# Gate and up projections of a ConvFFN by Strassen's algorithm: seven block products in place of eight

## The chip, the cores and the metric

One core of a Trainium2 chip runs the whole decoder layer as one program. The metric is device time in microseconds (us) of that core. The engines named here are PE (TensorE: matmuls, with PEld for its weight loads), DVE (VectorE), ACT (ScalarE), POOL (GpSimd) and SP (the queue that issues the DMAs).

## The reference, cut to what matters

The layer ends with a gated ConvFFN on 2,048 prompt tokens and 8 sample tokens (2,056 in all), width 1,024, inner width 2,816:

```python
hn = rms_norm(x, g_pre_ffn)
gate, ffn_buf = causal_conv(hn @ w_gate, ffn_buf, ffn_conv_w)   # width 3
x = x + rms_norm((silu(gate) * (hn @ w_up)) @ w_down, g_post_ffn)
```

The change is in `hn @ w_gate` and `hn @ w_up`. All of it is float32.

## The kernel before, in words

The program runs stages one after the other: norm and token-major projection (`np`), feature-major projection (`fp`), index (`ix`), scan (`sn`), attention (`at`), mixer output and cross-attention (`mc`), the FFN's gate and up projections (`fu`, `stage_ffn_up`) and its down projection (`fd`, `stage_ffn_down`). Each stage has one block per engine. An engine works through its own instructions in the order written and waits on semaphores; no scheduler moves anything.

A float32 product is made of float32r matmuls: a value is split into a rounded high part and the rest, and `split_matmul` (L149 to L156) issues high x high, high x low and low x high for each of the eight 128-row pieces of the depth.

`stage_ffn_up` loops over 22 tiles of 128 inner features. Per tile, SP loads 1 MB of gate and up weights into one of two buffers (`fu_w`, L2939); POOL makes the high parts (L2993) and the low parts (L2995) of a whole tile at a time; PE runs five token chunks (four of 412, one of 408), each for gate and for up, 24 matmuls apiece: 240 per tile, 5,280 in the stage. ACT copies the ten PSUM banks out (L3009); then DVE does the causal convolution over all 2,056 tokens (L3048 to L3053), ACT the SiLU (L3013), DVE the product with up (L3058), and SP stores the tile to `scratch_act` (L2945). The moving operand, `hn`, is split once at the start (ACT L3019, DVE L3037) and stays on chip.

After the last tile, SP waits for all matmuls and begins to load the down projection's weights and activations into the space of `hn` (`DownFirst`, L3068). `stage_ffn_down` has 17 token tiles; its first tile waits for weights as ACT and DVE split them (L3211, L3245).

Of the kernel before, what the change touches and what calls it, by code (L numbers as in the profile page):

```python
# [27 lines left out]
P = 128  # L28
# [3 lines left out]
NB = 8  # L32
# [2877 lines left out]
def stage_ffn_up(nc, A, hn_all, hn_lo, F):  # L2910


    with Scope(nc, "fu") as s:
        G = KT * P
        w, w_lo = s.sb_twin("w", [P, 2, 2 * G])
        extra = s.sb("extra", [P, FT, FFN_EXTRA])
        raw = s.sb("raw", [P, 2 + NTOK])
        up = s.sb("up", [P, NTOK])
        w_hi = s.sb("w_hi", [P, 2, 2 * G], F32R)
        one = s.sb("one", [P, 1])  # L2920
        hn_hi = s.sb("hn_hi", [P, KT, NPAD], F32R)
# [12 lines left out]
        with nc.Block() as block:
            @block.sync
            def _(sp):
                def load(i):
                    wait(sp, c_mm, 2 * NCH * (i.t - 1))
                    sp.dma_start(w[:, i.u], A["w_gu"][i.t]).then_inc(c_w[i.u], 16)  # L2939

                def store(i):
# [12 lines left out]
                sp.wait_ge(c_mm, 2 * NCH * FT)
                sp.wait_ge(c_store, 16 * (FT - 2))
                F.load_w(sp, A, 0)
                F.load_a(sp, A, 0)
                F.load_w(sp, A, 1)
                F.load_w(sp, A, 2)
                F.load_w(sp, A, 3)  # L2960
                store(Turn(FT // 2 - 1, 1))
                sp.wait_ge(c_store, 16 * FT)
                sp.wait_ge(c_tail, 16 * FT)
# [482 lines left out]
```

## Time and profile before

| | us |
|---|---|
| median of 3 runs | 4138.53 (4112.81 to 4142.03) |
| span of the profiled execution | 4109.2; no other time of it is given |
| PE busy in the span | 3789.1 (92%) |
| DVE, ACT, POOL busy | 1947.1, 1667.5, 622.2 |
| `fu` stage, first work to the next stage's first | 2551.9 to 3571.9: 1020.0 |
| matmuls of `fu`, first to last start | 2561.0 to 3550.7 |
| matmuls of `fd`, first start | 3577.3 |

Times in the rows are counted from the span's start. A matmul's own duration reaches from its start to a modelled end and overlaps the next one; the distance between two starts is what PE pays for one. Busy shares are of a whole span or window, so a stage is read from its own window.

### The profile page before, as it was taken

Reading aid. Unit: us, or ns where it says so; the run is one execution under the profiler, and the core shown is the slowest. Engines: PE = TensorE matmul, PEld = TensorE weight load, DVE = VectorE, ACT = ScalarE, POOL = GpSimd, SP = SyncE. Lnnn points to the kernel's source line nnn. Section 1 sums busy time; section 2 is a strip of 40 time slices with the busy share of each in tenths; the row PEclk is TensorE's granted clock in tenths of the full one; section 3 lists DMA queues with packets and bytes.
Section 4 is the critical chain, followed back from the end, with each engine's and each line's share of the span. In section 5 each row is a group of like instructions: output and inputs, shape, how many; then the busy total and the mean of one; then the engine's idle time right before and its main releaser. Section 6 shows DMA issues by size and latency. Waiting matters only on the chain. (4 is left out here: it accounts for less than half of the span.)

```text
span 4109.2 us, 53978 instructions
## 1 busy us (share of the span) xinstructions
PE 3789.1 (92%) x20439; PEld 3231.6 (79%) x20439; DVE 1947.1 (47%) x3131; ACT 1667.5 (41%) x2860; POOL 622.2 (15%) x395
## 2 busy tenths in 40 slices
PE   8999999696888888699799997999999999799999
PEld 7889999444877877588555555999999999777777
DVE  3235541695898888698377544211211221321111
ACT  5532122596999999465322333111111111311111
POOL 0012221002344443000023000121121112000000
PEclk9999999776999999799999997999999999899999
DMA  3221224501111111510344321111111111422222
GB/s 116 93 72 64 77 92 174 122 8 43 43 34 39 46 35 35 136 45 27 130 134 121 121 73 54 40 46 42 42 63 42 42 62 43 164 80 86 85 73 66
DMA packets 200902, 299.18 MB, mean 73 GB/s; under 512 B 27868, under 2 KB 160660, under 8 KB 188284
## 3 DMA queue, kind: packets, MB, share of 16 engines
q1 hardware_dynamic: 198380, 296.69, 22.2%
q8 instruction: 109, 1.79, 0.2%
q14 instruction: 77, 0.63, 0.0%
q10 hardware_dynamic: 2336, 0.07, 0.0%
HBM read 193.96 MB, written 103.47 MB: 72 GB/s over the span
## 5 line engine op out<-in xcount | busy, mean ns | idle before, releaser
L1830 ACT ACTIVATE sn_junk<-sc_score,sl_nfb 128x768 bf16<-128x768 f32 (+11 forms) x384 | 551.1, 1438 | 1.2 <-DVE sl_nfb L1810 0.9
L3048 DVE TENSOR_SCALAR fu_acc<-fu_raw,fu_extra 128x2048 f32<-128x2048 f32 x22 | 28.3, 1286 | 746.2 <-ACT fu_up L3009 746.2
L156 PE MATMUL fu_p_g<-fu_hn_hi,fu_w_hi 128*128 128x412 f32 (+1 forms) x880 | 307.4, 349 | 11.4 <-DVE fu_w_lo L3041 11.4
L156 PE MATMUL fu_p_g<-fu_hn_hi,fu_w_lo 128*128 128x412 f32 (+1 forms) x880 | 309.6, 352 | 0.0
L156 PE MATMUL fu_p_u<-fu_hn_hi,fu_w_lo 128*128 128x412 f32 (+1 forms) x880 | 308.7, 351 | 0.0
L156 PE MATMUL fu_p_g<-all_hn_lo,fu_w_hi 128*128 128x412 f32 (+1 forms) x880 | 308.2, 350 | 0.0
L156 PE MATMUL fu_p_u<-all_hn_lo,fu_w_hi 128*128 128x412 f32 (+1 forms) x880 | 306.9, 349 | 0.0
L156 PE MATMUL fu_p_u<-fu_hn_hi,fu_w_hi 128*128 128x412 f32 (+1 forms) x880 | 306.2, 348 | 0.0
L156 PE MATMUL fp_p_o<-fp_hn_hi,h_w_hi 128*128 128x412 f32 (+1 forms) x840 | 294.6, 351 | 8.8 <-DVE h_hn_lo L464 8.8
L3172 PE MATMUL fd_p_o<-fd_w_hi,fd_a_hi 128*128 128x512 f32 x680 | 271.9, 400 | 26.2 <-DVE all_hn_lo L3245 26.2
L156 PE MATMUL fp_p_o<-fp_hn_hi,h_w_lo 128*128 128x412 f32 (+1 forms) x840 | 293.8, 350 | 0.0
L156 PE MATMUL fp_p_o<-h_hn_lo,h_w_hi 128*128 128x412 f32 (+1 forms) x840 | 293.3, 349 | 0.0
L2711 PE MATMUL mc_p_mix<-wt_w_out,mc_mix 128*128 128x512 f32 x544 | 256.3, 612 | 24.4 <-DMA wt_w_out<-in_w_out 10.1
L3174 PE MATMUL fd_p_o<-fd_w_hi,all_hn_lo 128*128 128x512 f32 x680 | 265.2, 390 | 0.0
L2711 PEld LDWEIGHTS mc_p_mix<-wt_w_out,mc_mix 128*128 128x128 f32 x544 | 100.0, 194 | 136.1 <-issue 129.2
L3009 ACT ACTIVATE fu_up<-fu_p_u 128x412 f32<-128x412 f32 (+1 forms) x110 | 56.5, 514 | 352.0 <-PE fu_p_u L156 352.0
L434 ACT ACTIVATE fp_raw<-fp_p_o 128x412 f32<-128x412 f32 (+1 forms) x105 | 53.8, 512 | 353.0 <-PE fp_p_o L156 288.8
L3009 ACT ACTIVATE fu_raw<-fu_p_g 128x412 f32<-128x412 f32 (+1 forms) x110 | 56.7, 515 | 332.6 <-PE fu_p_g L156 280.3
L2993 POOL TENSOR_TENSOR fu_w_hi<-fu_w,fu_one 128x2048 fp32r<-128x2048 f32 x21 | 75.6, 3601 | 762.6 <-DMA fu_w<-in_w_gu 738.9
L156 PEld LDWEIGHTS fu_p_g<-fu_hn_hi,fu_w_hi 128*128 128x128 f32 x880 | 166.1, 189 | 12.1 <-DVE fu_w_lo L3041 11.8
L3172 PEld LDWEIGHTS fd_p_o<-fd_w_hi,fd_a_hi 128*128 128x128 f32 x680 | 128.1, 188 | 56.3 <-issue 30.3
L156 PEld LDWEIGHTS fu_p_g<-all_hn_lo,fu_w_hi 128*128 128x128 f32 x880 | 166.1, 189 | 1.9
(496 smaller groups left out, 8739.3 us busy)
## 6 DMA issues: line engine op xcount, KB each, us to landing
scratch_act<-fu_acc SPq DMA_DIRECT2D x22, 1088.0 KB, 4.9
fu_w<-in_w_gu SPq DMA_DIRECT2D x22, 1024.0 KB, 6.8
all_hn<-scratch_act SPq DMA_DIRECT2D x34, 640.0 KB, 4.6
scratch_conv<-fp_acc SPq DMA_DIRECT2D x14, 1028.0 KB, 3.9
scratch_halves<-fp_acc_lo SPq DMA_DIRECT2D x14, 1024.0 KB, 7.4
h_w<-in_w_fm SPq DMA_DIRECT2D x21, 512.0 KB, 3.6
scratch_tm<-h_out SPq DMA_DIRECT2D x17, 524.0 KB, 2.9
np_x<-in_x SPq DMA_DIRECT2D x17, 512.0 KB, 3.8
```

The lines of the kernel that those rows point to most:

```text
L156: last = pe.matmul(out, a, b, start=k == 0, stop=k == n - 1)
L434: act.activation(raw[:, i.u, 3 + at:3 + at + n], ps[:, c, 0:n], ACT.Copy).then_inc(c_raw, 1)
L1830: act.activation(self.junk[0:p, j % 2, 0:w], src, ACT.Sign, bias=self.nfb[0:p, n:n + 1].bitcast(F32), accum_out=self.cnt[0:p, n:n + 1]).th ...
L2711: last = pe.matmul(p_mix[:, c], mix[:, t % 2, k], wo[:, k, bass.ts(c, CHUNK)], start=k == 0, stop=k == KT - 1)
L2993: pool.tensor_tensor(hi, a, one[:].broadcast_to([P, 2 * G]), ALU.mult).then_inc(c_split, 1)
L3009: act.activation(dst, bank[:, 0:n], ACT.Copy).then_inc(c_cp, 1)
L3048: dve.tensor_scalar(a, raw[:, 2:2 + SEQ], taps(i.t, 2), None, ALU.mult)
L3172: pe.matmul(ps[:, t % 2, c], a_hi[:, j % RING, i], w_hi[u][:, i, n], start=f == 0, stop=False)
L3174: last = pe.matmul(ps[:, t % 2, c], a_lo[:, j % RING, i], w_hi[u][:, i, n], start=False, stop=False)
```

## The change

The depth (eight pieces) and a span of tokens are each cut in halves, and gate and up stand as the two halves of the output. That is a 2 x 2 by 2 x 2 block product, which Strassen's algorithm (in Winograd's form) makes of seven products instead of eight. Three token spans, of 2 x 384, 2 x 384 and 2 x 260 tokens, are gone through one after the other, each over all 22 feature tiles: 66 units. A unit has 7 products of 12 matmuls (384 or 260 columns wide), so 84 matmuls: 5,544 in the stage.

Weights are loaded anew in each span (66 loads of 1 MB), and so are their splits: per unit DVE makes three sums of 512-element quarters and a fourth in place (`combine`), ACT seven high parts (`high`), POOL seven low parts (`low`), through a ring of four. After the products DVE adds the seven PSUM banks together (`add_...`, seven adds) and ACT copies the first one. The two-token history that the convolution needs from the span before is carried in `tail`. At the start of each span, seven moving operands of 1,536 (1,040) elements a partition are made and split: ACT the high parts, DVE the four sums and three low parts, POOL four low parts. The loops are written out in full where the kernel before had hardware loops. Early in the third span, SP issues the first 8.1 MB of the down projection's loads at once (`begin`); the kernel before issued part of them after the last matmul and the rest in the next stage.

The core of the diff (the new lines of the stage; the old ones stand in the kernel above):

```diff
+class Halves:
+    SPANS = [(0, 384), (768, 384), (1536, 260)]
+    A11, A12, A21, A22 = range(4)
+    S2, S1, S3 = range(3)
+    ORDER = 7
+    RING = 4
+    @staticmethod
+    def tokens(p, half):
+        at, n = Halves.SPANS[p]
+        return slice(at + half * n, at + half * n + n)
-def stage_ffn_up(nc, A, hn_all, hn_lo, F):
+def stage_ffn_up(nc, A, hn, F):
...
+        val, v_lo = s.sb_twin("v", [P, O, HK, H])
+        v_hi = s.sb("v_hi", [P, O, HK, H], F32R)
+        w = s.sb("w", [P, 2, 4, G])
+        sums = s.sb("sums", [P, 3, G])
+        w_hi, w_lo = s.sb("w_hi", [P, RING, G], F32R), s.sb("w_lo", [P, RING, G], F32R)
...
+        raw = s.sb("raw", [P, 2, 2 + 2 * H])
+        up = s.sb("up", [P, 2 * H])
+        acc = s.sb("acc", [P, 2 * H])
+        ps = [s.ps(f"m{o}", [P, CHUNK]) for o in range(O)]
+        unit = lambda i: (i // FT, i % FT, i % 2)
+        opens = lambda i: i % FT == 0
+        closes = lambda i: (i + 1) % FT == 0 and i + 1 < UNITS
...
                 def load(i):
+                    if i < UNITS:
+                        wait(sp, c_lo, O * (i - 1))
+                        sp.dma_start(w[:, i % 2], A["w_gu"][i % FT].rearrange("p (a n) -> p a n", n=G)
+                                     ).then_inc(c_w[i % 2], 16)
                 def store(i):
...
+                for i in range(UNITS):
+                    load(i + 2)
+                    if i == UNITS - FT + 2:
+                        sp.wait_ge(c_vdve, 3 * len(Halves.SPANS))
+                        sp.wait_ge(c_vpool, 4 * len(Halves.SPANS))
+                        F.begin(sp, A)
+                    store(i)
...
+                def product(i, o):
+                    n, j = span(i)[1], O * i + o
+                    pe.wait_ge(c_lo, j + 1)
+                    a_hi, a_lo = w_hi[:, j % RING], w_lo[:, j % RING]
+                    split_matmul(pe, ps[o][:, 0:n], [(a_hi[:, bass.ts(k, P)], a_lo[:, bass.ts(k, P)], v_hi[:, o, k, 0:n],
+                                                      v_lo[:, o, k, 0:n]) for k in range(HK)]).then_inc(c_prod, 1)
+                for i in range(UNITS):
+                    p, f, u = unit(i)
+                    before = 7 * (i - 1)
+                    if opens(i):
+                        pe.wait_ge(c_vdve, 3 * p + 1)
+                    wait(pe, c_ea, i)
+                    product(i, 0)
+                    if opens(i):
+                        pe.wait_ge(c_vdve, 3 * p + 2)
+                    wait(pe, c_ed, before + 2)
+                    product(i, 1)
+                    if opens(i):
+                        pe.wait_ge(c_vpool, 4 * p + 2)
+                    product(i, 2)
...
+                def low(j):
+                    pool.wait_ge(c_hi, j + 1)
+                    pool.tensor_tensor(w_lo[:, j % RING], factor(j // O, j % O), w_hi[:, j % RING].bitcast(F32),
+                                       ALU.subtract).then_inc(c_lo, 1)
+                def moving_low(p, o):
+                    n = Halves.SPANS[p][1]
+                    pool.wait_ge(c_vhi, O * p + vhi_at[o] + 1)
+                    pool.tensor_tensor(v_lo[:, o, :, 0:n], val[:, o, :, 0:n], v_hi[:, o, :, 0:n].bitcast(F32),
+                                       ALU.subtract).then_inc(c_vpool, 1)
+                for j in range(O * UNITS):
+                    low(j)
+                    i, o = divmod(j, O)
+                    p = i // FT
+                    if opens(i):
+                        if o == 3:
+                            pool.wait_ge(c_tsum, 4 * p + 2)
+                            moving_low(p, 3)
+                            pool.wait_ge(c_tsum, 4 * p + 3)
+                            moving_low(p, 2)
+                        if o == 4:
+                            moving_low(p, 4)
+                        if o == 5:
+                            moving_low(p, 5)
...
+                def high(j):
+                    if not 0 <= j < O * UNITS:
+                        return
+                    i, o = divmod(j, O)
+                    act.wait_ge(c_w[i % 2], 16 * (i // 2 + 1))
+                    if o in (2, 3, 4, 6):
+                        act.wait_ge(c_sum, 4 * i + {4: 1, 2: 2, 3: 3, 6: 4}[o])
+                    wait(act, c_prod, j - RING + 1)
+                    act.activation(w_hi[:, j % RING], factor(i, o), ACT.Copy).then_inc(c_hi, 1)
...
+                for i in range(-1, UNITS):
+                    p = (i + 1) // FT
+                    if i >= 0:
+                        carry_in(i)
+                        first(i)
+                        if opens(i):
+                            moving_high(p, 6)
+                    high(O * i + 4)
+                    if closes(i):
+                        moving_high(p, 0)
+                    high(O * i + 5)
+                    if closes(i):
+                        moving_high(p, 1)
+                    if i >= 1:
+                        carry_out(i - 1)
+                        silu(i - 1)
+                    high(O * i + 6)
+                    high(O * i + 7)
+                    high(O * i + 8)
+                    if closes(i):
+                        moving_high(p, 3)
+                    high(O * i + 9)
+                    if closes(i):
+                        moving_high(p, 2)
+                        moving_high(p, 5)
+                    high(O * i + 10)
+                    if closes(i):
+                        moving_high(p, 4)
...
+                def add(i, o, src, dst):
+                    n = span(i)[1]
+                    dve.wait_ge(c_prod, O * i + o + 1)
+                    dve.tensor_tensor(dst, ps[o][:, 0:n], src, ALU.add).then_inc(c_ed, 1)
...
+                def combine(i):
+                    u, m = i % 2, 4 * i
+                    a11, a12, a21, a22 = (w[:, u, q] for q in range(4))
+                    s2, s1, s3 = (sums[:, q] for q in range(3))
+                    dve.wait_ge(c_w[u], 16 * (i // 2 + 1))
+                    wait(dve, c_lo, O * i)
+                    dve.tensor_tensor(s3, a11, a21, ALU.subtract).then_inc(c_sum, 1)
+                    dve.wait_ge(c_sum, m + 1)
+                    dve.tensor_tensor(s2, a22, s3, ALU.subtract).then_inc(c_sum, 1)
+                    dve.tensor_tensor(s1, a21, a22, ALU.add).then_inc(c_sum, 1)
+                    dve.wait_ge(c_sum, m + 3)
+                    dve.tensor_tensor(a21, a12, s2, ALU.subtract).then_inc(c_sum, 1)
...
+                for i in range(-1, UNITS):
+                    p = (i + 1) // FT
+                    if i >= 0:
+                        add_2_6(i)
+                    if i >= 1:
+                        mul(i - 1)
+                    if i >= 0 and opens(i):
+                        moving_low(p, 6, 1, 1)
+                    if closes(i):
+                        moving_low(p, 0, 0, 0)
+                        moving_low(p, 1, 1, 0)
+                    if i + 1 < UNITS:
+                        combine(i + 1)
+                    if i >= 0:
+                        add_7_5(i)
+                    if closes(i):
+                        moving_sum(p, 3, quarter(p, 0, 1), quarter(p, 0, 0))
+                    if i >= 0:
+                        add_4(i)
+                    if closes(i):
+                        n = Halves.SPANS[p][1]
+                        dve.wait_ge(c_tsum, 4 * p + 1)
+                        moving_sum(p, 2, quarter(p, 1, 1), val[:, 3, :, 0:n])
+                        dve.wait_ge(c_tsum, 4 * p + 2)
+                        moving_sum(p, 5, quarter(p, 1, 0), val[:, 2, :, 0:n])
+                    if i >= 0:
+                        add_3(i)
+                    if closes(i):
+                        moving_sum(p, 4, quarter(p, 1, 1), quarter(p, 0, 1))
+                    if i >= 0:
+                        conv(i)
+                mul(UNITS - 1)
...
+    def begin(self, sp, A):
+        for g in range(4):
+            self.load_w(sp, A, g)
+        for j in range(2):
+            self.load_a(sp, A, j)
+        sp.dma_start(self.w_rest, A["w_down"][:, self.S:FT]).then_inc(self.c_rest, 16)
+        sp.dma_start(self.x, A["x2"][0]).then_inc(self.c_x, 16)
```

On POOL, where the stage begins (one piece of the difference: `-` the loop over tiles of the kernel before, with 2,048 elements an instruction, `-L90` its counter; `+` the first unit of the first span; `fu_one` is a column of ones, `fu_v` the moving operand, `fu_sums` the weight sums):

```order
-L2993 TENSOR_TENSOR fu_w_hi<-fu_w,fu_one 128x2048
-L2994 ISA
-L2995 TENSOR_TENSOR fu_w_lo<-fu_w,fu_w_hi 128x2048
-L90 REGISTER_ALU
-L90 COMPARE_AND_BRANCH
-L2934 UNCONDITIONAL_BRANCH
+L3036 UNCONDITIONAL_BRANCH
+L3040 TENSOR_TENSOR fu_w_lo<-fu_w,fu_w_hi 128x512 x2
+L3040 TENSOR_TENSOR fu_w_lo<-fu_sums,fu_w_hi 128x512 x2
+L3046 TENSOR_TENSOR fu_v_lo<-fu_v,fu_v_hi 128x1536 x2
+L3040 TENSOR_TENSOR fu_w_lo<-fu_sums,fu_w_hi 128x512
+L3046 TENSOR_TENSOR fu_v_lo<-fu_v,fu_v_hi 128x1536
```

Both operands of each of these lie in SBUF. The weights' high parts are now ACT's, and POOL has 462 low parts of weights and 12 of the moving operand.

On DVE, the kernel before does this once a tile, in the 45 us of the tile's matmuls:

```order
L3048 TENSOR_SCALAR fu_acc<-fu_raw,fu_extra 128x2048
L3049 TENSOR_SCALAR fu_acc<-fu_raw,fu_extra 128x8
L3052 SCALAR_TENSOR_TENSOR fu_acc<-fu_raw,fu_extra,fu_acc 128x2048
L3053 SCALAR_TENSOR_TENSOR fu_acc<-fu_extra,fu_acc 128x8
L3052 SCALAR_TENSOR_TENSOR fu_acc<-fu_raw,fu_extra,fu_acc 128x2048
L3053 SCALAR_TENSOR_TENSOR fu_acc<-fu_extra,fu_acc 128x8
L3058 TENSOR_TENSOR fu_acc<-fu_acc,fu_up 128x2056
```

With the change it does this in each unit, from the product with up of the unit before to the convolution of its own (`fu_p_m0` to `fu_p_m6` are the seven PSUM banks, `fu_sums` the weight sums):

```order
L3229 TENSOR_TENSOR fu_acc<-fu_acc,fu_up 128x768
L3185 TENSOR_TENSOR fu_sums<-fu_w 128x512
L3187 TENSOR_TENSOR fu_sums<-fu_w,fu_sums 128x512
L3188 TENSOR_TENSOR fu_sums<-fu_w 128x512
L3190 TENSOR_TENSOR fu_w<-fu_w,fu_sums 128x512
L3149 TENSOR_TENSOR fu_u3<-fu_p_m4,fu_raw 128x384
L3149 TENSOR_TENSOR fu_up<-fu_p_m3,fu_u3 128x384
L3149 TENSOR_TENSOR fu_raw<-fu_p_m3,fu_raw 128x384
L3149 TENSOR_TENSOR fu_up<-fu_p_m5,fu_u3 128x384
L3149 TENSOR_TENSOR fu_raw<-fu_p_m6,fu_raw 128x384
L3217 TENSOR_SCALAR fu_acc<-fu_raw,fu_extra 128x768
L3219 SCALAR_TENSOR_TENSOR fu_acc<-fu_raw,fu_extra,fu_acc 128x768 x2
```

The four weight sums (L3185 to L3190), the convolution and the product with up read SBUF alone; the adds (L3149; two more, of banks 2 and 1, stand ahead of L3229) read PSUM and SBUF.

On ACT, one unit with the change reads as follows (the kernel before has ten PSUM copies and the SiLU there):

```order
L3074 ACTIVATE fu_w_hi<-fu_w 128x512 x3
L3074 ACTIVATE fu_w_hi<-fu_sums 128x512 x2
L3089 ACTIVATE fu_raw<-fu_p_m 128x384
L3074 ACTIVATE fu_w_hi<-fu_sums 128x512
L3074 ACTIVATE fu_w_hi<-fu_w 128x512
L3103 ACTIVATE fu_tail<-fu_raw 128x2
L3108 ACTIVATE fu_acc<-fu_acc 128x768
```

The last two of these rows wait for DVE's convolution, and the high part of a unit's seventh factor, the first of the three at the top, stands behind them.

## Rows read from the trace of the kernel before

**Rows 1.** Busy time by stretch: window, length, PE, PEld, DVE, ACT, POOL, clock, DMA share, GB/s.

```profile
2800.00:3000.00 200.00, 200.00 (x1071) 199.03 (x1070) 34.82 (x28) 31.35 (x51) 41.11 (x10) 1.00 0.15 54
3550.00:3577.00 27.00, 1.06 (x6) 0.72 (x4) 11.28 (x10) 7.53 (x7) 0.00 (x0) 0.62 0.84 310
```

**Rows 2.** Instructions of L156: count, duration min/median/max, first and last start, forms.

```profile
L156 PE MATMUL fu_p_g<-fu_hn_hi,fu_w_hi x880: 342/349/712, 2561.0 to 3545.9; 128*128 128x412 f32 x154, 128*128 128x408 f32 x22
...
L156 PE MATMUL fu_p_u<-fu_hn_hi,fu_w_lo x880: 345/350/375, 2568.4 to 3550.7; 128*128 128x412 f32 x154, 128*128 128x408 f32 x22
```

**Rows 3.** Timeline of the FFN-up stage's ends: start, duration, engine, line [idle before].

```profile
2551.92 2.95 ACT L3019 ACTIVATE fu_hn_hi<-all_hn 128x3296 fp32r<-128x3296 f32 x1 [5.19 <-PEq L137]
...
3562.87 0.35 SPq L2945 DMA_DIRECT2D scratch_act<-fu_acc  x1
3571.89 0.39 SPq L3095 DMA_DIRECT2D all_hn<-scratch_act  x1
```

**Rows 4.** Timeline of PE in attention, float32r matmuls of 256 and 384 columns.

```profile
1755.30 0.28 PE L2001 MATMUL at_p_l<-at_k,at_q_hi 128*128 128x256 f32 x1
1755.42 0.29 PE L2002 MATMUL at_p_l<-at_k,at_q_lo 128*128 128x256 f32 x1
...
1829.81 0.33 PE L2001 MATMUL at_p_l<-at_k,at_q_hi 128*128 128x384 f32 x1
1829.98 0.34 PE L2002 MATMUL at_p_l<-at_k,at_q_lo 128*128 128x384 f32 x1
```

**Rows 5.** Timeline of DVE and POOL in the feature-major projection, one tile.

```profile
354.28 2.54 POOL L164 TENSOR_TENSOR h_w_hi<-h_w,h_one 128x1024 fp32r<-128x1024 f32 x1 [17.30 <-DMA h_w<-in_w_fm]
356.90 2.39 POOL L166 TENSOR_TENSOR h_w_lo<-h_w,h_w_hi 128x1024 fp32r<-128x1024 f32 x1
...
354.99 1.86 DVE L478 SCALAR_TENSOR_TENSOR fp_acc<-fp_extra,fp_acc 128x8 f32<-128x8 f32 x1
356.99 4.45 DVE L477 SCALAR_TENSOR_TENSOR fp_acc<-fp_raw,fp_extra,fp_acc 128x2048 f32<-128x2048 f32 x1
...
361.71 2.35 DVE L477 SCALAR_TENSOR_TENSOR fp_acc<-fp_raw,fp_extra,fp_acc 128x2048 f32<-128x2048 f32 x1
```

**Rows 6.** Timeline of DVE and POOL in the mixer stage.

```profile
2111.30 1.21 DVE L2515 TENSOR_TENSOR all_hn<-mc_p_t,wt_g_pre_ffn 128x1024 f32<-128x1024 f32 x1
2112.43 2.44 DVE L2465 TENSOR_TENSOR mc_x<-mc_x,mc_yh 128x1024 f32<-128x1024 f32 x1
...
2111.44 2.35 POOL L629 TENSOR_TENSOR all_hn<-all_hn 128x1024 f32<-128x1024 f32 x1
```

**Rows 7.** Groups by line and form: count, busy us, mean ns of one, idle before.

```profile
L2995 POOL TENSOR_TENSOR fu_w_lo<-fu_w,fu_w_hi 128x2048 fp32r<-128x2048 f32 x21 | 97.2, 4629 | 1.6
L850 POOL TENSOR_TENSOR sn_y<-sn_y,sn_xd 128x512 f32<-128x512 f32 x16 | 20.4, 1272 | 94.4 <-DVE sn_y L1146 94.4
L3052 DVE SCALAR_TENSOR_TENSOR fu_acc<-fu_raw,fu_extra,fu_acc 128x2048 f32<-128x2048 f32 x44 | 103.5, 2351 | 5.9 <-DVE fu_acc L3049 0.2
L1733 DVE SCALAR_TENSOR_TENSOR sc_score<-ix_rel,ix_ws,sc_score 128x512 f32<-128x512 f32 x196 | 136.2, 742 | 0.4 <-ACT ix_rel L1700 0.3
L3048 DVE TENSOR_SCALAR fu_acc<-fu_raw,fu_extra 128x2048 f32<-128x2048 f32 x22 | 28.3, 1286 | 746.2 <-ACT fu_up L3009 746.2
L1730 DVE TENSOR_SCALAR sc_score<-ix_rel,ix_ws 128x512 f32<-128x512 f32 x28 | 12.7, 479 | 4.6 <-ACT ix_rel L1700 4.5
L1016 DVE TENSOR_TENSOR sn_qk<-sn_qkv,sn_rn 128x512 f32<-128x512 f32 x16 | 10.9, 682 | 8.6 <-ACT sn_rn L902 8.6
L1005 DVE TENSOR_TENSOR sn_T<-sn_T,sn_p_la 128x512 f32<-128x512 f32 x80 | 54.5, 681 | 10.6 <-PE sn_p_la L1342 10.4
L3013 ACT ACTIVATE fu_acc<-fu_acc 128x2056 f32<-128x2056 f32 x22 | 42.3, 1922 | 151.5 <-DVE fu_acc L3053 151.5
L3211 ACT ACTIVATE fd_w_hi<-fd_w 128x1024 fp32r<-128x1024 f32 x10 | 9.6, 1044 | 0.0
```

**Rows 8.** DMA issues of the page: bytes each, median us from issue to landing.

```profile
fu_w<-in_w_gu SPq DMA_DIRECT2D x22, 1024.0 KB, 6.8
```

More of the change, by code:

```diff
@@ L2954, in _ @@
[L2954 to L2963, printed above, removed]
+                    p, f, u = unit(i)
+                    at, n = span(i)
+                    wide = NPAD - at if p == len(Halves.SPANS) - 1 else 2 * n
@@ new lines, in first, with carry_in @@
+                def first(i):
+                    n = span(i)[1]
+                    act.wait_ge(c_prod, O * i + 1)
+                    act.activation(raw[:, i % 2, 2:2 + n], ps[0][:, 0:n], ACT.Copy).then_inc(c_ea, 1)
+                def carry_in(i):
+                    p, f, u = unit(i)
+                    wait(act, c_conv, i - 1)
+                    if p:
+                        act.wait_ge(c_keep, i - FT + 1)
+                        act.activation(raw[:, u, 0:2], tail[:, f, 0:2], ACT.Copy)
@@ new lines, in carry_out @@
+                def carry_out(i):
+                    p, f, u = unit(i)
+                    end = 2 + 2 * span(i)[1]
+                    m = 2 + NB if p == len(Halves.SPANS) - 1 else 2
+                    act.wait_ge(c_conv, i + 1)
+                    act.activation(tail[:, f, 0:m], raw[:, u, end - m:end], ACT.Copy).then_inc(c_keep, 1)
+                def silu(i):
+                    act.wait_ge(c_conv, i + 1)
+                    m = 2 * span(i)[1]
+                    act.activation(acc[:, 0:m], acc[:, 0:m], ACT.Silu).then_inc(c_act, 1)
@@ L3043, in body @@
[L3043 to L3053 removed]
+                dve.memset(raw[:, :, 0:2], 0.0).then_inc(c_zero, 1)
@@ new lines, in conv @@
+                def conv(i):
+                    p, f, u = unit(i)
+                    link = Link(dve, c_dve, 2 * i)
+                    n = 2 * span(i)[1]
+                    end = p == len(Halves.SPANS) - 1
+                    m = n - NB if end else n
+                    dve.wait_ge(c_ed, 7 * i + 7)
+                    wait(dve, c_store, 16 * i)
+                    if end and opens(i):
+                        dve.memset(acc[:, n:NPAD - span(i)[0]], 0.0)
+                    a, b = acc[:, 0:m], acc[:, m:n]
+                    for j in (2, 1, 0):
+                        old = raw[:, u, 2 + m:2 + n] if j == 2 else extra[:, f, 4 + NB * j:4 + NB * (j + 1)]
+                        if j == 2:
+                            ins = dve.tensor_scalar(a, raw[:, u, j:j + m], taps(f, j), None, ALU.mult)
+                        else:
+                            ins = dve.scalar_tensor_tensor(a, raw[:, u, j:j + m], taps(f, j), a, ALU.mult, ALU.add)
+                        if end and j == 2:
+                            ins = dve.tensor_scalar(b, old, taps(f, j), None, ALU.mult)
+                        elif end:
+                            ins = dve.scalar_tensor_tensor(b, old, taps(f, j), b, ALU.mult, ALU.add)
```

207 lines of the change are left out of this document (92 added, 115 removed).

## The prediction

> **What bounds the kernel now.** I read the windows by stage first, then the groups by line and form, then the timelines of DVE and POOL in stages where both are busy at once, because the change puts work on both where the stage before had little.
>
> In the middle of the stage PE is busy for the whole window: 1,071 matmuls in 200.00 us are 186.7 ns each, at the full clock of 2.4 GHz (granted 1.00), while DVE, ACT and POOL do 34.82, 31.35 and 41.11 us of work [rows 1]. So PE bounds the stage. The matmuls run from 2561.0 to 3550.7 [rows 2], 990 us of the 1,020 between the stage's first work and the next stage's [rows 3]. The last store is issued at 3562.87 and the next stage begins at 3571.89 [rows 3].
>
> **What the change does to PE.** It has 5,544 matmuls for 5,280, but shorter ones. In attention, starts of 256-column float32r matmuls are 0.12 us apart and of 384-column ones 0.17 [rows 4]; between 0.12 and the 186.7 ns of about 411 columns a line gives 0.175 for 384 and 0.122 for 260. A unit of 84 is thus 14.7 us in the two wide spans and 10.2 in the third: 44 x 14.7 + 22 x 10.2 = 871 us, 119 less than 990. That gain is there only if the other engines deliver a unit in that time, so their price per unit is next.
>
> **Prices.** All are from one group of rows [rows 7]; between two sizes I take the straight line. POOL: 512 elements 1.27 us, 2,048 elements 4.63, so 2.19 ns each: 1.27, 3.51 and 2.43 for 512, 1,536 and 1,040. DVE with two inputs: 512 elements 0.68, and by the slope of the scalar-tensor-tensor rows (0.742 at 512, 2.351 at 2,048: 1.05 ns) 0.95 for 768, 0.69 for 520, 1.76 for 1,536, 1.24 for 1,040, 0.55 for 384, 0.42 for 260. A convolution tap is 1.01 (768) or 0.75 (520); its first instruction, 0.479 at 512 and 1.286 at 2,048, is 0.61 or 0.48. ACT, from 1.044 at 1,024 and 1.922 at 2,056 elements: 0.61 for 512, 0.82 for 768, 0.61 for 520, 0.17 for two.
>
> So per wide unit DVE has four sums (2.7), seven adds (3.9), a convolution (2.6) and a product with up (0.95): 10.2. POOL has seven low parts: 8.9. ACT has seven high parts, one copy, SiLU and carries: about 6. Each alone is below PE's 14.7. By busy shares the change gains; by what follows it does not.
>
> **DVE and POOL keep each other out.** In the feature-major projection a tap of 2,048 elements takes 2.35 us alone, and 4.45 when it begins 0.1 us behind a POOL instruction of 2.39 [rows 5]. It lost 2.10 of the 2.30 that POOL had left. There, too, an 8-element operation takes 1.86 when it starts within POOL's [rows 5]; it has no work to speak of, it waits. A sum of two SBUF operands takes 2.44 us in the mixer when it begins inside POOL's 2.35, while a DVE instruction of the same size with one operand in PSUM takes 1.21 beside the same POOL instruction [rows 6]. So an instruction of DVE on SBUF alone waits until POOL's current one ends, and the reverse; the adds on PSUM do not. What comes back, 0.2 us per blocked instruction, is its fixed part, done while it waits.
>
> The Trainium skill says so as a rule: page "SBUF — State Buffer", section "Who interferes with whom", has DVE and GpSimd share a port pair under an exclusive lock, which a DVE instruction with two SBUF inputs contends for and one with a single SBUF input does not. By that rule nothing at all is given back; the rows agree on who is locked out, and differ by 0.2 of 2.30.
>
> Locked work of a wide unit is POOL's 8.9 and DVE's sums, convolution and product, 6.3: 15.2, or 14.4 if four blocked instructions get 0.2 back each. In the third span it is 15.0 and 14.2, because the low parts and sums do not shrink with the tokens and the eight sample tokens add small instructions. So the pair alone is at PE's level in the wide spans and 4 us above it in the third.
>
> **The chain of a unit.** The order adds to it. DVE's sums open a unit: four at 0.68 with two POOL instructions thrust in between (2 x (1.27 - 0.2)): 4.9. Five of the adds follow, waiting for nothing of POOL: 2.75 (third span 2.1). The convolution, 2.63 with again two POOL instructions in between: 4.8 (third 4.7). Then ACT's carry, SiLU and the high part of the seventh factor, which stands behind SiLU on ACT: 0.17 + 0.82 + 0.61 = 1.6 (third 1.4). Then POOL's low part of it, 1.27. The next unit's sums overwrite that factor's quarter of the buffer pair and wait for that low part, so the circle closes; 0.2 for hand-overs. Sum: 4.9 + 2.75 + 4.8 + 1.6 + 1.27 + 0.2 = 15.5 us, in the third span 14.6. Two POOL instructions per stretch is what alternation gives; no row shows this loop. The bounds are none (11.2 and 10.3) and one more pair of waits (17.6 and 16.7). I take two, since POOL has seven to place in each unit and DVE's PSUM work covers only three of them (3.9 / 1.27).
>
> By the Trainium skill's rule above, the four insertions would cost 1.27 apiece, 0.8 us more in each of 63 units: 4,252 in place of the 4,202 to which the rows lead.
>
> **A span's opening.** PE can't start product after product before the moving operands are split. Locked work of POOL: 7 x 1.27 + 4 x 3.51 = 22.9; of DVE: 6.3 + 7 x 1.76 = 18.6; 41.5 together. In the third span four at 2.43 and seven at 1.24 make 33.3. The bounds: if half overlaps, 33 and 24; no more than the sum. I take the sum, as the instructions are long and what comes back is small beside them.
>
> **The sum.** 2 x (41.5 + 21 x 15.5) + 33.3 + 21 x 14.6 = 1,074; a lead-in of 2 us; 7 at the end for SiLU, the last product and a store of a third of the size, whose landing took 9.0 before [rows 3]. That is 1,083 for 1,020: **+63 us**, a span of 4,172 for 4,109.2. The median of the runs is 4,138.5, 29 above the profiled span; I add the difference to it: **4,202**.
>
> **What I cost at nothing.** Three times the weight loads, 66 of 1 MB: a load lands in 6.8 us [rows 8] and is asked for one unit, some 15 us, ahead; two buffers hide it. The early loads of the down projection: 8.1 MB at the 310 GB/s that the end of the stage moved [rows 1] is 26 us ahead of the next weights in the queues, against some 28 us that two units give; if the cover fails, up to 12 us once. The next stage's own start, 3571.89 to its first matmul at 3577.3, is a table load and splits and stays. Stores, 66 for 22, follow nothing that PE needs.
>
> **Rivals.**
> A, faster, the other side: the insertions do not cost. POOL's low parts fall beside DVE's PSUM adds and its waits, the loop is 11.2, PE bounds with 14.7 and 10.3, openings are 33, 33 and 24: 2 x (33 + 309) + 24 + 216 + 9 = 933, -87: 4,051. It decides where an ordinary unit averages less than 14.2 us ((1,020 - 9 - 116.3) / 63), insertions below some 3 us. For it: PSUM adds are 3.9 us of DVE's 10.2 and unaffected [rows 6]. Against it: the locked sum is 14.4 by itself. Chance 0.07.
> B, insertions cost half: 13.4 a loop, so PE's 14.7 in wide spans, 12.5 in the third, openings 37, 37, 28: 2 x (37 + 309) + 28 + 262 + 9 = 991, and 1,005 with 0.2 us of hand-over that PE waits for in each unit: -15, 4,124. For it: POOL runs ahead by up to a ring of four. Chance 0.19.
> C, one more pair of waits a unit: 17.6 and 16.7: +130 on 63 units, 4,334. For it: each engine's instruction may wait for every one of the other's, 11 a unit. Chance 0.06.
> D, PE's weight loads set the pace: they are busy 199.03 of 200.00 [rows 1], and if they stay at 0.187 us, a unit is 15.7 in every span, +95 with the openings: 4,233. Against it: the 256-column rows, 0.12 apart [rows 4]. Chance 0.03.
> The forecast has 0.65, its own range 4,165 to 4,260.
>
> **Range and chances.** About 1%, 41 us, is what a measurement of this kernel can tell from no change. Under 4,097 lies A and a little of B: 0.09. Above 4,180 lie the forecast for the most part, C and D: 0.67. Between them B and the forecast's lower end: 0.24. The range, 4,120 to 4,265, leaves out A, C and the lower half of B.
>
> **What would show it.** Right: PE idle in each unit, ended by POOL's low part; units 15 to 16 us apart in the wide spans and 14 to 15 in the third, where PE's work is 10.2; sums and taps of DVE well above 0.68 and 1.01; gaps of 20 us and more on PE where spans begin. Matmul starts of 0.175 and 0.122. Wrong: PE without gaps in wide units; DVE's sums at their lone price beside POOL; units a third shorter in the third span; or PE waiting for a weight load's landing.

## The result, and the profile after

The changed kernel takes 4,156.38 us (median of 6 runs, 4,154.34 to 4,183.07) against 4,137.34 before (6 runs, 4,112.81 to 4,142.03). The ratio on record is 1.0087, 95% interval 1.005 to 1.0125: slower by 0.87%, some 36 us. The two medians are only 19 us apart, as executions lie on levels some 25 us apart: five of the six before at 4,136 to 4,142, above the profiled one (4,112.81), four of the six after at 4,154 to 4,157, beside the profiled one (4,154.34). The forecast was +63 us with a range of 4,120 to 4,265. The range holds the time, but the outcome that I held likeliest, slower by over 1% (0.67), did not come: 0.87% lies within 1%, to which I gave 0.24. It is a close call, as the interval reaches beyond 1% and the stage's 43.3 us below are 1.05% of the span.

The stages ahead of `fu`, whose code no kernel here changes, end anywhere from 2,551 to 2,578 us, from one execution to the next, so below I compare the length of the stage: from the first high part of its moving operand to the first high part of the next stage's activations. That was 1,021.3 us before (2551.92 [rows 3] to 3573.18) and is 1,064.6 now, +43.3, all of the 43.4 between the two profiled spans (4,152.6 and 4,109.2). The end before, then start and end after:

```profile
3573.18 1.27 ACT L3193 ACTIVATE fd_a_hi<-all_hn 128x1280 fp32r<-128x1280 f32 x1
...
2551.46 2.85 ACT L3084 ACTIVATE fu_v_hi<-all_hn 128x1536 fp32r<-128x1536 f32 x2 [5.34 <-DVE fu_raw L3144]
...
3616.05 1.27 ACT L3398 ACTIVATE fd_a_hi<-all_hn 128x1280 fp32r<-128x1280 f32 x1
```

By stretch (columns as in [rows 1]; a piece of a wide span, then of the third):

```profile
2650.00:2850.00 200.00, 197.21 (x1120) 193.27 (x1119) 178.67 (x200) 71.04 (x135) 135.70 (x93) 1.00 0.27 97
3400.00:3580.00 180.00, 143.46 (x1070) 139.64 (x1071) 159.71 (x229) 63.83 (x140) 126.75 (x91) 0.93 0.28 100
```

PE has 2.79 us of gaps in 200 in the wide span and 36.5 in 180 in the third; DVE shows 89% busy in both, where it had 17% before [rows 1]. But "busy" here holds waiting.

The granted clock is 1.00 in the wide span and 0.93 in the third: where PE has gaps in every unit, the clock is at 1.2 in place of 2.4 GHz for part of some units. That is not what makes the third span's units long. Two neighbours, one at the full clock and one at a mean of 0.88, last 14.13 and 14.15 us, although PE is busy for 10.57 and 11.83 (a unit each, from its first weight sum to the next unit's):

```profile
3373.03:3387.16 14.13, 10.57 (x84) 10.15 (x84) 12.55 (x18) 4.94 (x11) 9.80 (x8) 1.00 0.26 97
3387.16:3401.31 14.15, 11.83 (x84) 11.63 (x84) 12.58 (x19) 5.06 (x11) 9.82 (x8) 0.88 0.27 98
```

The groups by line and form (columns as in [rows 7]):

```profile
L3040 POOL TENSOR_TENSOR fu_w_lo<-fu_w,fu_w_hi 128x512 fp32r<-128x512 f32 x264 | 395.6, 1518 | 497.9 <-ACT fu_w_hi L3074 497.8
L3219 DVE SCALAR_TENSOR_TENSOR fu_acc<-fu_raw,fu_extra,fu_acc 128x768 f32<-128x768 f32 x88 | 140.0, 1591 | 3.1
L3185 DVE TENSOR_TENSOR fu_sums<-fu_w 128x512 f32<-128x512 f32 x66 | 111.5, 1689 | 87.7 <-POOL fu_w_lo L3040 87.7
L3187 DVE TENSOR_TENSOR fu_sums<-fu_w,fu_sums 128x512 f32<-128x512 f32 x66 | 106.7, 1616 | 2.3
L3149 DVE TENSOR_TENSOR fu_raw<-fu_p_m,fu_raw 128x384 f32<-128x384 f32 x176 | 92.9, 549 | 16.1 <-PE fu_p_m L156 16.1
L3217 DVE TENSOR_SCALAR fu_acc<-fu_raw,fu_extra 128x768 f32<-128x768 f32 x44 | 67.1, 1526 | 1.5
L3190 DVE TENSOR_TENSOR fu_w<-fu_w,fu_sums 128x512 f32<-128x512 f32 x66 | 45.7, 692 | 2.3
L3188 DVE TENSOR_TENSOR fu_sums<-fu_w 128x512 f32<-128x512 f32 x66 | 44.8, 679 | 0.0
L3221 DVE TENSOR_SCALAR fu_acc<-fu_raw,fu_extra 128x8 f32<-128x8 f32 x22 | 25.6, 1164 | 0.0
```

The four weight sums are the same work, yet the first two take 1.69 and 1.62 us and the last two 0.68 and 0.69. The eight-element instruction takes 1.16. The adds on PSUM keep 0.55, the price of the prediction.

One unit in full, DVE and then POOL (start, duration, engine, line, last the idle time before it). DVE's copies of this pattern are 15.03 us apart:

```profile
2801.79 0.96 DVE L3229 TENSOR_TENSOR fu_acc<-fu_acc,fu_up 128x768 f32<-128x768 f32 x1
2804.01 1.69 DVE L3185 TENSOR_TENSOR fu_sums<-fu_w 128x512 f32<-128x512 f32 x1 [1.25 <-POOL fu_w_lo L3040]
2805.73 1.66 DVE L3187 TENSOR_TENSOR fu_sums<-fu_w,fu_sums 128x512 f32<-128x512 f32 x1
2807.31 0.68 DVE L3188 TENSOR_TENSOR fu_sums<-fu_w 128x512 f32<-128x512 f32 x1
2808.03 0.69 DVE L3190 TENSOR_TENSOR fu_w<-fu_w,fu_sums 128x512 f32<-128x512 f32 x1
2808.64 0.55 DVE L3149 TENSOR_TENSOR fu_u<-fu_p_m,fu_raw 128x384 f32<-128x384 f32 x1
...
2810.63 0.55 DVE L3149 TENSOR_TENSOR fu_raw<-fu_p_m,fu_raw 128x384 f32<-128x384 f32 x1
2811.21 1.59 DVE L3217 TENSOR_SCALAR fu_acc<-fu_raw,fu_extra 128x768 f32<-128x768 f32 x1
2812.83 2.98 DVE L3219 SCALAR_TENSOR_TENSOR fu_acc<-fu_raw,fu_extra,fu_acc 128x768 f32<-128x768 f32 x2
2815.73 1.01 DVE L3149 TENSOR_TENSOR fu_raw<-fu_p_m,fu_raw 128x384 f32<-128x384 f32 x2
```

```profile
2802.36 4.49 POOL L3040 TENSOR_TENSOR fu_w_lo<-fu_w,fu_w_hi 128x512 fp32r<-128x512 f32 x3 [3.44 <-ACT fu_w_hi L3074]
2808.18 4.19 POOL L3040 TENSOR_TENSOR fu_w_lo<-fu_sums,fu_w_hi 128x512 fp32r<-128x512 f32 x3 [1.34 <-ACT fu_w_hi L3074]
2812.35 1.60 POOL L3040 TENSOR_TENSOR fu_w_lo<-fu_w,fu_w_hi 128x512 fp32r<-128x512 f32 x1
```

The sums stretch while POOL's three run (2802.36 to 2806.85) and are short where they begin while POOL idles; the convolution's first instruction takes 1.59 for 0.61 and its two taps 2.98 for 2.03 beside the next POOL instructions; the five adds between them don't mind. That is four insertions a unit of about 1.0 us each (an insertion is a POOL instruction that a DVE instruction waits for).

PE, wide and third span (the answers to [rows 4]), and the waits of PE and DVE (us in total, times, longest; the first three of PE in the whole stage, the last of DVE in the third span's first 100 us):

```profile
2820.20 0.33 PE L156 MATMUL fu_p_m<-fu_v_hi,fu_w_hi 128*128 128x384 f32 x1
2820.37 0.33 PE L156 MATMUL fu_p_m<-fu_v_lo,fu_w_hi 128*128 128x384 f32 x1
...
3449.98 0.28 PE L156 MATMUL fu_p_m<-fu_v_hi,fu_w_lo 128*128 128x260 f32 x1
3450.10 0.28 PE L156 MATMUL fu_p_m<-fu_v_hi,fu_w_hi 128*128 128x260 f32 x1
```

```profile
PE fu_p_m L156 <- POOL fu_w_lo L3040: 77.8, 64, 10.8
PE fu_p_m L156 <- POOL fu_v_lo L3046: 56.1, 6, 19.0
PE fu_p_m L156 <- DVE fu_raw L3149: 2.3, 1, 2.3
...
DVE fu_acc L3217 <- DMA scratch_act<-fu_acc: 6.9, 1, 6.9
```

Starts are 0.173 us apart (median) at 384 columns and 0.119 at 260. PE waits for POOL's low parts, 77.8 us for the weights' and 56.1 for the moving operand's at the openings. The end (the answers to [rows 3]):

```profile
3601.71 0.43 DVE L3149 TENSOR_TENSOR fu_raw<-fu_p_m,fu_raw 128x260 f32<-128x260 f32 x1 [2.23 <-PE fu_p_m L156]
3605.46 0.70 DVE L3229 TENSOR_TENSOR fu_acc<-fu_acc,fu_up 128x520 f32<-128x520 f32 x1 [0.80 <-ACT fu_acc L3108]
3606.55 0.43 SPq L2995 DMA_DIRECT2D out_ffn_tail<-fu_tail  x1
3614.76 1.28 ACT L3393 ACT_TABLE_LOAD   x1 [9.33 <-PEq L137]
```

From there to the next stage's first matmul, 3620.12, it is 5.4 us, as before.

Units and stages of all kernels. A unit is the distance between the first weight sums of two units, the median in the first wide span and in the third; an opening is that distance less the ordinary units in it (the first from the stage's start). Each row is one profiled execution. Ordinary units repeat to 0.02 us, but single units behind an opening differ by up to 1.3 us between two executions of the same code, so 2 us of a stage's length can be chance:

| kernel | wide unit | third span's | openings | stage |
|---|---|---|---|---|
| before | | | | 1,021.3 |
| changed | 15.03 | 14.14 | 41.6, 40.4, 32.5 | 1,064.6 |
| one more reading POOL instruction | 15.47 | 14.71 | | 1,093.9 |
| one more writing POOL instruction | 15.04 | 14.15 | | 1,066.3 |
| convolution from PSUM | 14.56 | 13.30 | | 1,022.8 |
| sums wait less | 14.94 | 13.98 | | 1,058.8 |
| all weight low parts on DVE | 15.10 | 13.62 | | 1,046.0 |
| early loads spread | 15.03 | 14.14 | | 1,062.8 |
| mix | 14.56 | 11.21 | 28.0, 31.6, 25.7 | 959.7 |
| mix, loads spread | 14.56 | 11.21 | 28.0, 31.6, 25.7 | 948.4 |
| even spans | 14.40 | 14.91 | | 1,055.0 |
| mix, loads spread, even spans | 13.25 | 13.06 | | 934.9 |

### The profile page after: what moved, and what is told of

Read it like the earlier page. It is cut to its first block and busy times, and to the rows that moved or that the text cites. A ratio compares the mean times of both kernels' runs of the same rounds, so it can differ in the third digit from the quotient of the medians.

```text
span 4152.6 us, 56741 instructions
## 1 busy us (share of the span) xinstructions
PE 3716.1 (89%) x20703; PEld 3143.7 (76%) x20703; DVE 2648.5 (64%) x4048; ACT 1872.4 (45%) x3337; POOL 1170.5 (28%) x826
## 5 line engine op out<-in xcount | busy, mean ns | idle before, releaser
L156 PE MATMUL fu_p_m<-fu_v_hi,fu_w_hi 128*128 128x384 f32 (+1 forms) x1848 | 609.7, 330 | 136.2 <-POOL fu_w_lo L3040 77.8
L156 PE MATMUL fu_p_m<-fu_v_lo,fu_w_hi 128*128 128x384 f32 (+1 forms) x1848 | 601.2, 325 | 0.0
L156 PE MATMUL fu_p_m<-fu_v_hi,fu_w_lo 128*128 128x384 f32 (+1 forms) x1848 | 600.8, 325 | 0.0
L3040 POOL TENSOR_TENSOR fu_w_lo<-fu_w,fu_w_hi 128x512 fp32r<-128x512 f32 x264 | 395.6, 1518 | 497.9 <-ACT fu_w_hi L3074 497.8
L156 PEld LDWEIGHTS fu_p_m<-fu_v_hi,fu_w_hi 128*128 128x128 f32 x1848 | 362.8, 196 | 155.0 <-issue 83.9
L156 PEld LDWEIGHTS fu_p_m<-fu_v_lo,fu_w_hi 128*128 128x128 f32 x1848 | 363.2, 197 | 0.0
L156 PEld LDWEIGHTS fu_p_m<-fu_v_hi,fu_w_lo 128*128 128x128 f32 x1848 | 362.7, 196 | 0.0
L3040 POOL TENSOR_TENSOR fu_w_lo<-fu_sums,fu_w_hi 128x512 fp32r<-128x512 f32 x198 | 287.1, 1474 | 110.3 <-ACT fu_w_hi L3074 110.1
L156 PE MATMUL fp_p_o<-fp_hn_hi,h_w_hi 128*128 128x412 f32 (+1 forms) x840 | 294.3, 350 | 8.8 <-DVE h_hn_lo L464 8.8
L156 PE MATMUL fp_p_o<-fp_hn_hi,h_w_lo 128*128 128x412 f32 (+1 forms) x840 | 293.5, 349 | 0.0
L156 PE MATMUL fp_p_o<-h_hn_lo,h_w_hi 128*128 128x412 f32 (+1 forms) x840 | 293.1, 349 | 0.0
L3219 DVE SCALAR_TENSOR_TENSOR fu_acc<-fu_raw,fu_extra,fu_acc 128x768 f32<-128x768 f32 (+1 forms) x132 | 192.8, 1460 | 4.7
L3074 ACT ACTIVATE fu_w_hi<-fu_w 128x512 fp32r<-128x512 f32 x264 | 152.3, 620 | 76.0 <-PE fu_p_m L156 74.2
```

Of the source, the lines that this page charges most:

```text
L156: last = pe.matmul(out, a, b, start=k == 0, stop=k == n - 1)
L3040: pool.tensor_tensor(w_lo[:, j % RING], factor(j // O, j % O), w_hi[:, j % RING].bitcast(F32), ALU.subtract).then_inc(c_lo, 1)
L3074: act.activation(w_hi[:, j % RING], factor(i, o), ACT.Copy).then_inc(c_hi, 1)
L3219: ins = dve.scalar_tensor_tensor(a, raw[:, u, j:j + m], taps(f, j), a, ALU.mult, ALU.add)
```

## Experiments

**One more POOL instruction that reads SBUF.** (`fu_idle` is a tile of its own.)

```diff
+                    if o == 5:
+                        pool.wait_ge(c_idle, i + 1)
+                        pool.tensor_tensor(idle[:], idle[:], idle[:], ALU.add).then_inc(c_idle, 1)
```

> After POOL's sixth low part of each unit, one more POOL instruction (384 elements, reads and writes a tile of its own that nobody waits for; 0.99 us by the line through the rows of before) where POOL idles for 3.4 us and DVE does its taps. Theory L (DVE and POOL lock each other out): a tap waits for it, 0.7 to 1.0 us more per unit, 15.7 to 16.0 for 15.0 in the wide spans and 14.8 to 15.1 for 14.1 in the third; the stage 45 to 65 us longer. Rival H (the loop of waits alone sets the unit, DVE's long durations are something else): POOL has the time free, 0 to 5 us.

0.44 and 0.57 more per unit, the stage 29.3 longer: the side of L, but half the size. DVE's two taps and POOL's new instruction there:

```profile
2844.05 3.43 DVE L3224 SCALAR_TENSOR_TENSOR fu_acc<-fu_raw,fu_extra,fu_acc 128x768 f32<-128x768 f32 x2
...
2845.12 1.54 POOL L3056 TENSOR_TENSOR fu_idle<-fu_idle 128x384 f32<-128x384 f32 x1
```

It began beside the first of the taps, and its 0.99 were partly over when the second began: 3.43 for 2.98. An instruction in POOL's idle time costs the loop what it takes from DVE. H falls.

**One more POOL instruction that only writes.**

```diff
+                    if o == 5:
+                        wait(pool, c_idle, i)
+                        pool.memset(idle[:], 0).then_inc(c_idle, 1)
```

> As the run with one more reading POOL instruction, but it is a memset of 1,536 bytes, which only writes SBUF; some 1.3 us if it goes by elements. If any POOL instruction locks DVE out: 0.9 to 1.1 us more per unit, the stage 55 to 70 us longer. If, as the Trainium skill says (page SBUF - State Buffer, section Who interferes with whom), DVE's two-input instructions only meet POOL's reads: 0 to 10 us, and the taps beside it at their lone 1.02.

Units of 15.04 and 14.15, the stage +1.7: nothing. The memset lies in the middle of the taps and these keep their 2.98:

```profile
2838.15 2.99 DVE L3223 SCALAR_TENSOR_TENSOR fu_acc<-fu_raw,fu_extra,fu_acc 128x768 f32<-128x768 f32 x2
...
2839.21 1.37 POOL L3055 MEMSET fu_idle<- 128x1536 uint8 x1
```

Beside these taps it is a read on POOL that costs, not a write. The Trainium skill, page "SBUF — State Buffer", section "Who interferes with whom", says so, and this trace agrees: 2.99 beside the memset, 3.43 beside the reading instruction.

**The convolution reads PSUM.** The number and order of DVE's instructions stay; only where one input lies is changed.

```diff
-                            ins = dve.scalar_tensor_tensor(a, raw[:, u, j:j + m], taps(f, j), a, ALU.mult, ALU.add)
+                            ins = dve.scalar_tensor_tensor(a, seen, taps(f, j), a, ALU.mult, ALU.add)
```

> The convolution reads a constant from an eighth PSUM bank in place of the gate's output (that part is left out of the result); number, size and order of DVE's instructions stay. Theory L: the three instructions no longer wait for POOL's; the wide unit falls from 15.0 to PE's 14.6, the third span's from 14.1 to 12.5 to 13.3; the stage 30 to 45 us shorter. Rival H: DVE does the same work (its first instruction even at the slower rate of one input from PSUM, +0.25), units stay at 15.0 to 15.3 and 14.1 to 14.4.

14.56 and 13.30, the stage 41.8 shorter. The taps take 1.03 beside a POOL instruction that keeps its own 1.29:

```profile
2824.53 2.07 DVE L3224 SCALAR_TENSOR_TENSOR fu_acc<-fu_p_fix,fu_extra,fu_acc 128x768 f32<-128x768 f32 x2
...
2824.92 1.29 POOL L3042 TENSOR_TENSOR fu_w_lo<-fu_sums,fu_w_hi 128x512 fp32r<-128x512 f32 x1 [1.15 <-ACT fu_w_hi L3076]
```

As L expected: DVE's stretch comes from where it reads. This one fact is nearly as large as the whole loss: without the convolution's share of the meetings the stage is back at 1,022.8.

**DVE's sums wait less.**

```diff
-                    wait(dve, c_lo, O * i)
+                    wait(dve, c_lo, O * i - 2)
```

> DVE's weight sums wait for the fifth low part of the unit before, which is the last that reads the sums, and no longer for the seventh. Theory C (the circle through SiLU, the seventh high part and its low part costs a unit 1.3 us in which DVE idles): that idle time goes, wide units at PE's 14.6, third span 13.0 to 13.6, the stage 25 to 40 us shorter. Rival S (the plain sum of locked work is the bound already): 15.0 to 14.6 at most in the wide spans, 14.1 stays in the third, 0 to 17 us shorter.

14.94 and 13.98, the stage 5.8 shorter; 4,151.17 us, 1.0068 of the kernel before (1.0039 to 1.0098). C falls, S stands in the main (it had the third span's unit stay at 14.1). DVE's idle 1.25 us ahead of the sums is gone, and now all four sums are blocked:

```profile
2832.51 1.78 DVE L3185 TENSOR_TENSOR fu_sums<-fu_w 128x512 f32<-128x512 f32 x1
2834.32 1.66 DVE L3187 TENSOR_TENSOR fu_sums<-fu_w,fu_sums 128x512 f32<-128x512 f32 x1
2835.90 1.78 DVE L3188 TENSOR_TENSOR fu_sums<-fu_w 128x512 f32<-128x512 f32 x1
2837.71 1.66 DVE L3190 TENSOR_TENSOR fu_w<-fu_w,fu_sums 128x512 f32<-128x512 f32 x1
```

The idle time was where POOL worked undisturbed. Without it, POOL's work comes between DVE's instructions: DVE is busy for 196.16 of 200.00 us in the wide span, while POOL idles for 4.1 us in each unit.

**All weight low parts on DVE.**

```diff
-                    low(j)
+                    if not on_dve(i, o):
+                        low(j)
...
+                    low(i, 5)
+                    low(i, 6)
```

(The rest, on DVE too, behind the add of bank 5 and behind the convolution; `on_dve` is true for all seven. DVE's sums wait for the fifth low part, as above.)

> All seven low parts of the weights go from POOL to DVE; POOL keeps those of the moving operand. DVE gets 7 x 0.66 = 4.6 us more work in every unit. Theory L (what costs is DVE and POOL meeting): 5 us of DVE's waiting go for these 4.6, so wide units stay at 15.0 to 15.3, and the third span's fall from 14.1 to 12.7 to 13.2; the stage, 1,064 us now, is 20 to 40 us shorter. Rival H (DVE's instructions are long here for another reason, and it is the engine with most to do): 17 to 19 us a unit, the stage 150 us and more longer.

15.10, as expected, and 13.62, which misses; the stage 18.6 shorter, just short of the 20. The third span has two patterns, and the granted clock tells them apart: a unit takes 12.5 us where the clock stays full and 13.6 where it falls for part of the unit (the fourth unit, and all from the ninth on). One of each:

```profile
3402.76:3415.24 12.48, 10.45 (x86) 10.09 (x86) 12.27 (x27) 5.48 (x11) 0.00 (x0) 1.00 0.31 112
3442.50:3456.12 13.62, 11.82 (x87) 11.64 (x86) 12.35 (x26) 5.42 (x11) 0.00 (x0) 0.87 0.27 103
```

DVE's busy time is nearly the same in both, and PE's is 1.37 us longer at the lower clock. At the full clock the unit is a little below the 12.7 to 13.2 expected. DVE does 4.6 us more in every unit, and an ordinary unit is at most 0.07 us longer: H is out.

**Early loads spread.**

```diff
-                        F.begin(sp, A)
+                    F.begin(sp, A, i - (UNITS - FT + 2))
```

> The changed kernel with only the early loads spread, one in each of eight units. If the 8.1 MB at once are what makes one unit of the third span 18.6 us long in place of 14.1: that unit falls to 14.1 to 14.5 and the stage is 4 to 5 us shorter. Rival: the bytes cost the same wherever they stand, eight units are 0.5 us longer each and the stage stays.

The unit of 18.6 us falls to 14.1. What it had waited for is not weights, as I wrote (below, of the mix with spread loads), but the store of `acc`, which stood behind the 8.1 MB: the wait of 6.9 us shown above. In the changed kernel's trace:

```profile
3328.70 12.49 SPq L3303 DMA_DIRECT2D all_hn<-scratch_act  x2
...
3345.32 0.48 SPq L2982 DMA_DIRECT2D scratch_act<-fu_acc  x1
```

The tile to store was done at 3339.05, but SP was still issuing the loads and came to the store at 3345.32; then it landed only at 3353.58, after 8.3 us, where such a store takes 2.1 (median). The stage is only 1.8 shorter, as two units elsewhere took 16.4 and 16.2 in this execution; the third span's twenty sum to 282.8 for 287.2.

**The mix.** DVE makes four low parts, POOL three, at times when DVE reads PSUM; DVE has all of the moving operand's, ACT the first tap. DVE's sums wait for the fifth low part, as above.

```diff
+        on_dve = lambda i, o: o not in (0, 1, 5) or opens(i)
...
+                        if o == 5:
+                            pool.wait_ge(c_prod, O * i + 3)
+                        if o == 0:
+                            pool.wait_ge(c_sum, 4 * i + 4)
...
+                    act.activation(acc[:, 0:n], raw[:, u, 2:2 + n], ACT.Copy, scale=taps(f, 2)).then_inc(c_tap, 1)
```

> A mix made for the lock: DVE makes four of the seven weight low parts (all seven in the first unit of a span) and all low parts of the moving operand, ACT the first tap of the convolution, POOL three low parts, which wait until DVE reads PSUM. Theory L: wide units at PE's own 14.6, the third span's at 11.0 to 11.8, the openings 10 to 15 us shorter each; the stage 960 to 990 us (before the change 1,020). Rival H: DVE has 2.0 us more in a unit (2.6 for four low parts, 0.6 less for the tap), units no shorter than 15.0 and 14.1, the stage 1,060 or longer.

14.56 and 11.21, the stage 959.7. The meetings are gone: no weight sum takes over 0.70 us and no tap over 1.03, and POOL's low parts take 1.29 on average, for 1.52 in the changed kernel (first row of the groups). The openings are 13.6, 8.8 and 6.8 shorter, two of three less than expected. H is out.

> The mix made for the lock, and the down projection's early loads issued one in each of eight units in place of all at once. The stage 4 to 8 us shorter than with the mix alone, since the one unit that waits for its weights no longer does. The whole kernel by theory L: 35 to 60 us below the kernel before, a ratio of 0.985 to 0.992; by H at or above it, 1.00 to 1.01.

The stage is 11.3 shorter than without the spreading, more than expected: in the mix without it ACT's tap waited 12.7 us for the store, and one unit took 22.7. In all 4,046.78 us, 0.9828 of the kernel before (0.9788 to 0.9868): this version beats both, by more than I expected of it.

**Even spans**, alone and with the mix:

```diff
-    SPANS = [(0, 384), (768, 384), (1536, 260)]
+    SPANS = [(0, 344), (688, 344), (1376, 340)]
```

> The changed kernel with three nearly equal token spans (2 x 344, 2 x 344, 2 x 340 for 2 x 384, 2 x 384, 2 x 260). PE's work is the same in sum, 13.1 to 13.3 us in every unit. Theory L: a unit costs by its weights, not its tokens; between 15.0 at 384 and 14.1 at 260 the line gives 14.7 for every unit, and the stage stays at 1,055 to 1,080 (1,064 now). Rival P (PE sets the wide units and the third span's are long for a cause of their own, the carried history or the sample tokens): 13.2 to 13.6 in the first two spans, the stage 40 to 60 us shorter.

14.40 and 14.91 where the line gave 14.7 for all: the stage 9.6 shorter, 1,055.0. PE's 13.2 is not reached, P falls. The span with the sample tokens and their small instructions is the dearer one at equal width.

> The mix made for the lock, with spread early loads and the three nearly equal spans. There DVE's own work bounds the third span's units at 11.2 where PE has 10, while PE has 14.56 in the wide ones. If DVE's work grows with the tokens as its rows say (0.5 for adds, 0.5 for taps and product at 340 tokens), it needs 12.2 to 12.5 and PE's 13.1 to 13.3 bounds every unit: the stage 10 to 20 us shorter than with uneven spans (948), the whole at 0.977 to 0.982 of the kernel before. If meetings of DVE and POOL come back at this size: 14 and more a unit, the stage 970 or longer.

13.25 and 13.06, 13.5 us less than with uneven spans; 4,046.08 us, 0.9818 (0.978 to 0.9855). The intervals of the two versions overlap, so that it is the better one rests on the stage alone. PE is the bound in the ordinary units:

```profile
2650.00:2850.00 200.00, 200.00 (x1270) 200.00 (x1269) 167.18 (x273) 95.30 (x167) 57.61 (x45) 1.00 0.30 106
3300.00:3450.00 150.00, 150.00 (x967) 150.00 (x966) 129.32 (x230) 74.24 (x140) 43.89 (x35) 1.00 0.35 125
```

## Why the prediction held, and where it did not

The mechanism is shown: seven products for eight do cut PE's work, and what takes the gain is DVE and POOL reading SBUF in turn. Step by step:

- **PE's price**: 0.175 and 0.122 forecast, 0.173 and 0.119 measured. Rival D is out.
- **The lock** held, for two-input instructions, for the convolution's first instruction, and not for adds on PSUM. That first instruction has a single tensor in SBUF as input, and takes 1.59 for 0.61 beside POOL. The rule in the prediction's words, that one with a single SBUF input does not contend, does not fit it. The Trainium skill, page "SBUF — State Buffer", section "Who interferes with whom", says this of one input only outside the 2-port modes, a condition that the prediction left out; whether the instruction ran in such a mode no run here shows.
- **The loop**: 15.5 forecast, 15.03; 14.6, 14.14. That is 42 x 0.47 + 21 x 0.46 = 29 us, more than the stage's whole excess of 20. The mis-sized term is the four insertions: 3.9 us (1.01 and 0.97 in the sums, 0.98 in the convolution's first instruction, 0.91 in its taps, which take 2.07 undisturbed) for 4 x 1.07 = 4.3. From start to start, the sums measured 4.63 for 4.9, the five adds 2.57 for 2.75, the convolution 4.61 for 4.8, the rest of the circle 3.2 for 3.1. The adds are shorter because I added up durations, and neighbours overlap by about 0.08 (2808.64 begins before 0.69 from 2808.03 is over), which [rows 6] show too (2112.43 begins before 1.21 from 2111.30 is over).
- **Why the loop is that long** I had half wrong. I let the circle through SiLU and the seventh low part set it and held the locked work, 14.4, for a lesser bound. Cutting the circle gave 0.09 us in the wide spans and 0.16 in the third. What is left is DVE going through its own instructions without a gap, five of them blocked: the four sums and the convolution's first instruction lose 0.97 to 1.10 each, 5.1 of the 14.94. The plain sum of locked work is near that in the wide spans (15.2; my 14.4 is further off), but in the third span 13.98 lies below both my 15.0 and my 14.2, and POOL idles for part of each unit. So the plain sum is an upper figure and not the bound itself, and that it is so near in the wide spans is in part luck. The Trainium skill's rule, page "SBUF — State Buffer", section "Who interferes with whom", that the other instruction fully blocks, leads to the 15.2, with nothing given back; a blocked sum measures 1.66 to 1.78 here, so 0.98 to 1.10 of POOL's 1.27 is lost.
- **Openings**: 43.5 with the lead-in, 41.5 and 33.3 forecast; 41.6, 40.4 and 32.5.
- **The end**: 7 forecast; 15.5 from where a further unit's sums would begin to 3614.76. I left out the last unit's own adds and convolution, which follow the last products.
- **The early loads**: 0 forecast; 4.5, by the store in the same queue. That stores "follow nothing that PE needs" was wrong: `acc` has one buffer, so the next convolution waits for the store.

Together 1,083 - 29.4 - 3.8 + 8.5 + 4.5 = 1,063, which is what the trace has from 2551.46 to 3614.76. The errors have both signs, so that the sum is nearer than its terms, by luck. That left 43 of the 63 us. The 20 us in between are less than half of the miss between 4,202 and 4,156. The rest comes from the 29 us that I added because the median of the kernel before lay that much above its profiled span: after the change it lies only 4 above (4,156.38 and 4,152.6). The forecast's own range, 4,165 to 4,260, just misses 4,156. The wider one holds it because it takes in the upper half of B. Rival B's 4,124 was nearer than my 4,202, but its mechanism is out: an insertion cost 1.0, not half.

## What to carry to other kernels

Add up, for each stretch, POOL's reading instructions and DVE's instructions on SBUF as if they were one engine; the busy shares of the two won't show that it is full. The sum is an upper figure: 15.2 and 15.0 here, where units took 15.03 and 14.14. Before moving work to an idle POOL, ask what DVE reads at that moment: work given to DVE itself, or put beside its PSUM reads, was worth 105 us here, together with a tap on ACT and a shorter wait of the sums. Removing a wait in such a loop alone gained little here (5.8 us), because the idle time was the other engine's turn.

## What was not expected of the hardware

A POOL memset of 1.37 us beside DVE's taps cost nothing, where a 0.99 us instruction that reads cost 0.4 to 0.6 us a unit. A store of 640 columns (0.33 MB) behind 8.1 MB of loads that were issued ahead of it held DVE up for 6.9 us, and the unit was 4.5 longer; with units of 11.2 us it was 11.4 longer. With all low parts on DVE, units of the third span took 12.5 us at the full clock and 13.6 where it fell for part of the unit; in the changed kernel such a fall cost nothing (14.13 and 14.15).
